# Row-group scores and logits, the attention up-projection whole and first, and five more dummy products before the router

## The diff under test

The block-diagonal key tiles go. Scores multiply 32-row slices (four row groups, each into a bank of its own), logits 64-row slices (two). VectorE makes two copies in place of four for the index keys; the copy of the attention keys moves from VectorE (two, masked) to ScalarE (one). VectorE's `take_low(5)` moves ahead of its second top-k. The heads now lie in the order 0, 2, 4, 6, 1, 3, 5, 7 in the logits. The up-projection of the attention branch is computed whole (8 tiles) before that of the other branch; VectorE merges two tiles at a time, first multiplying with the gate in place. SyncE's waits for four of the first loads change with it. Three dummies are added before the second token tile's transposes, two in their middle.

```diff
-            sp.wait_ge(w_used[slot_of(len(ORDER) + 1)], PRE_LOADS[slot_of(len(ORDER) + 1)])
+            sp.wait_ge(merge_mm, NJ // 2)
             load_down(0, 1)
...
-                group = 512 // keys
                 for m in range(2):
-                    for g in range(4 // group):
-                        last = mm(psum[:, 4 + m * (4 // group) + g, 0:group * keys], iqT[:, m, r * P:(r + 1) * P],
-                                  ikblk[:, g * group:(g + 1) * group, 0:keys], start=True, stop=True)
+                    for g in range(4):
+                        rows = slice(g * ID, (g + 1) * ID)
+                        last = mm(psum[:, 4 + g, m * keys:(m + 1) * keys], iqT[rows, m, r * P:(r + 1) * P],
+                                  ik4[rows, 0:keys], start=True, stop=True)
...
                 for m in range(4):
-                    dst = banks(4, 8)[:, m * 2 * keys:(m + 1) * 2 * keys]
-                    last = mm(dst, qT[:, m, r * P:(r + 1) * P], kblk[:, m, :, 0:keys], start=True, stop=True)
+                    for a in range(2):
+                        rows = slice(a * AD, (a + 1) * AD)
+                        dst = banks(4, 8)[:, (4 * a + m) * keys:(4 * a + m + 1) * keys]
+                        last = mm(dst, qT[rows, m, r * P:(r + 1) * P], kT[rows, m, 0:keys], start=True, stop=True)
...
-            for m in range(4):
-                up(up_a, m, y_a_high, y_a_low)
+            for m in range(NJ):
+                last = up(up_a, m, y_a_high, y_a_low)
+                if m % 2 and m < NJ - 1:
+                    last.then_inc(up_a_mm, 1)
+            last.then_inc(w_used[slot_of(up_a)], 1)
...
             for m in range(NJ):
-                if m >= 4:
-                    pe.wait_ge(merge_ready, m - 3)
-                    last = up(up_a, m, y_a_high, y_a_low)
-                if m == NJ - 1:
-                    last.then_inc(w_used[slot_of(up_a)], 1)
-                up(up_b, m, y_b_high, y_b_low).then_inc(merge_mm, 1)
+                if m % 2 == 0:
+                    pe.wait_ge(up_a_ready, m // 2 + 1)
+                last = up(up_b, m, y_b_high, y_b_low)
+                if m % 2:
+                    last.then_inc(merge_mm, 1)
...
                 for j in range(NJ):
+                    if r == 1 and j == 4:
+                        keep_warm(2, 1)
...
-            keep_warm(2, 1)
+            keep_warm(5, 1)
             h2_transposes(1)
...
             take_high(4)
+            chunk_done(2)
+            f(kT, proj(2).rearrange("p (m t) -> p m t", m=4), ACT.Copy).then_inc(evacuated[0], 1)
             act.wait_ge(score_mm, 2)
...
-            chunk_done(2)
-            for a in range(2):
-                rows = slice(a * AD, (a + 1) * AD)
-                last = v.tensor_copy(kblk[rows, :, a, :], proj(2)[rows, :].rearrange("p (m t) -> p m t", m=4))
-            last.then_inc(evacuated[0], 1)
+            take_low(5)
             top_keys(2, 0, score0, relu0)
-            take_low(5)
...
-                v.tensor_tensor(merge_a, psum[:, m % 4, 0:S], sig_a[:, cols], ALU.mult)
-                link(v.tensor_tensor(merge_b, psum[:, m % 4, S:2 * S], sig_b[:, cols], ALU.mult))
-                v.tensor_tensor(mergedT[:, m, :], merge_a, merge_b, ALU.add).then_inc(merge_ready, 1)
+                v.tensor_tensor(sig_a[:, cols], psum[:, b, :], sig_a[:, cols], ALU.mult).then_inc(up_a_ready, 1)
...
+                link(v.tensor_tensor(merge_b, psum[:, b, :], sig_b[:, cols], ALU.mult))
+                v.tensor_tensor(hT_region[:, cols], merge_b, sig_a[:, cols], ALU.add).then_inc(merge_ready, 1)
```

More of the change, by code:

```diff
@@ L187, in build @@
         qT = qk_region[:, 0:1024].rearrange("p (m t) -> p m t", m=4)
-        kblk = qk_region[:, 1024:3072].rearrange("p (m a t) -> p m a t", m=4, a=2)
+        kT = qk_region[:, 1024:2048].rearrange("p (m t) -> p m t", m=4)
         mixT = qk_region[:, 0:1024].rearrange("p (g t) -> p g t", t=P)
@@ L193, in build @@
         iqT = idx_region[:, 0:512].rearrange("p (m t) -> p m t", m=2)
-        ikblk = idx_region[:, 512:1536].rearrange("p (g t) -> p g t", g=4)
+        ik4 = idx_region[:, 512:512 + S]
         score1, score0 = score[:, 0:S], score[:, S:S + P]
@@ L248, in build @@
         choice_g = work0[:, 256:512].rearrange("p (r k e) -> p r k e", r=NT, k=TOP_K)
-        merge_a, merge_b = work0[:, 0:256], work0[:, 256:512]
+        merge_b = work0[:, 0:512]
         x_in = [sem("x_in0"), sem("x_in1")]
@@ L269, in build @@
             sem("y_a_low_ready"), sem("y_b_high_ready"), sem("y_b_low_ready"))
-        blocks_zero = sem("blocks_zero")
         evacuated = [sem("evacuated0"), sem("evacuated1")]
@@ L285, in build @@
                              "yb_mm", "yb_ready"))
+        up_a_mm, up_a_ready = sem("up_a_mm"), sem("up_a_ready")
         merge_mm, merge_ready, out_mm = sem("merge_mm"), sem("merge_ready"), sem("out_mm")
@@ L390, in _ @@
             load_gu(0, 0, 2)
+            sp.wait_ge(yb_ready, 1)
             load_gu(0, 0, 3)
             load_down(0, 0)
-            sp.wait_ge(w_used[slot_of(len(ORDER) + 1)], PRE_LOADS[slot_of(len(ORDER) + 1)])
+            sp.wait_ge(merge_mm, NJ // 2)
             load_down(0, 1)
             load_gu(1, 1, 0)
-            sp.wait_ge(merge_ready, NJ)
+            sp.wait_ge(merge_ready, NJ // 2)
             load_gu(1, 1, 1)
@@ L550, in values @@
                     cols = slice(h * AD, (h + 1) * AD)
-                    mm(dst[rows, h // 2, :], v_a[:, 0, cols], pT0[:, h, :], start=True, stop=False)
-                    last = mm(dst[rows, h // 2, P:S], v_a[:, 1, cols], pT1[:, h, :], start=False, stop=True)
+                    at = 4 * (h % 2) + h // 2
+                    mm(dst[rows, h // 2, :], v_a[:, 0, cols], pT0[:, at, :], start=True, stop=False)
+                    last = mm(dst[rows, h // 2, P:S], v_a[:, 1, cols], pT1[:, at, :], start=False, stop=True)
                 last.then_inc(ya_mm, 1)
@@ L645, in up @@
                 high, low = split_parts(n, UP_FORM)
-                dst = psum[:, m % 4, (n - len(ORDER)) * S:(n - len(ORDER) + 1) * S]
+                dst = psum[:, m // 2, (m % 2) * S:(m % 2 + 1) * S]
                 cols = slice(m * P, (m + 1) * P)
@@ L689, in _ @@
                 cols = slice(r * D + half * 512, r * D + (half + 1) * 512)
-                first = mm(psum[:, 4 + 2 * r + half, :], ident_r, x_high[:, cols], start=True, stop=False,
-                           skip_group_check=True)
+                mm(psum[:, 4 + 2 * r + half, :], ident_r, x_high[:, cols], start=True, stop=False,
+                   skip_group_check=True)
                 last = mm(psum[:, 4 + 2 * r + half, :], ident_r, x_low[:, cols], start=False, stop=True,
                           skip_group_check=True)
-                if (r, half) == halves[0]:
-                    first.then_inc(w_used[slot_of(up_b)], 1)
             last.then_inc(y_mm, 1)
@@ L722, in _ @@
                             pe.wait_ge(w_loaded[s], 16 * PRE_LOADS[s])
-                        pe.wait_ge(merge_ready, m + 1)
+                        if m % 2 == 0:
+                            pe.wait_ge(merge_ready, m // 2 + 1)
                     last = mm(psum[:, 4 + 2 * r + half, :], mergedT[:, m, r * P:(r + 1) * P],
@@ L896, in _ @@
             take_high(4)
+            chunk_done(2)
+            f(kT, proj(2).rearrange("p (m t) -> p m t", m=4), ACT.Copy).then_inc(evacuated[0], 1)
             act.wait_ge(score_mm, 2)
-            f(work0[:, :], banks(4, 6), ACT.Relu, scale=ID ** -0.5).then_inc(relu_ready, 1)
+            f(work0[:, :].rearrange("p (g k) -> p g k", g=4), psum[:, 4:8, 0:2 * P], ACT.Relu,
+              scale=ID ** -0.5).then_inc(relu_ready, 1)
             take_high(5)
@@ L1071, in _ @@
             chunk_done(0)
-            dve.wait_ge(blocks_zero, 2)
             v.tensor_copy(idx_region[:, 0:512], psum[:, 0, :])
             v.tensor_copy(wT, psum[96:96 + IH, 1, 0:S]).then_inc(wT_ready, 1)
-            for g in range(4):
-                rows = slice(32 * g, 32 * g + 32)
-                v.tensor_copy(ikblk[rows, g, :], psum[32 * (g % 3):32 * (g % 3) + 32, 1, 0:S])
+            v.tensor_copy(ik4[0:96], psum[0:96, 1, 0:S])
+            v.tensor_copy(ik4[96:P], psum[0:ID, 1, 0:S])
             def top_keys(n, r, sc, relu):
@@ L1082, in top_keys @@
                 link(v.tensor_scalar(sc, relu[:, 0, :], w_idx[:, r, 0:1], None, ALU.mult))
-                for h in range(1, IH):
-                    link(v.scalar_tensor_tensor(sc, relu[:, h, :], w_idx[:, r, h:h + 1], sc, ALU.mult, ALU.add))
+                for at in range(1, IH):
+                    h = 4 * (at % 2) + at // 2
+                    link(v.scalar_tensor_tensor(sc, relu[:, at, :], w_idx[:, r, h:h + 1], sc, ALU.mult, ALU.add))
                 own = sc[:, r * P:(r + 1) * P]
@@ L1209, in _ @@
                 dve.wait_ge(evacuated[n], len(ORDER) // 2)
[L1210 to L1214, removed]
-                v.tensor_tensor(merge_a, psum[:, m % 4, 0:S], sig_a[:, cols], ALU.mult)
```

(23 more changed lines are left out.)

## What the kernel has to compute

```python
def block(i):                                   # i: 128 queries
    s_h = jnp.einsum('bqhd,bsd->bqhs', qib, k_idx) * idx_scale      # 8 heads of 32
    score = jnp.einsum('bqhs,bqh->bqs', jax.nn.relu(s_h), wb)
    _, sel = lax.top_k(score, topk)                                 # 64 of up to 256 keys
    logits = jnp.einsum('bqhd,bqkhd->bqhk', qb, k[bidx, sel]) * scale   # 8 heads of 64
    ...
merged = (jax.nn.sigmoid(ga) * (y_a @ w_up_a[l])
          + jax.nn.sigmoid(gb) * (y_b @ w_up_b[l]))
x = x + merged @ w_out[l]
x = x + moe_ffn(rmsnorm(x, norm_ffn[l]), ...)   # router, top 4 of 32 experts, 12 MB of weights each
return rmsnorm(x, norm_final)
```

## The kernel as it stood

| what | value |
|---|---|
| time, median of 3 (range) | 1188.95 us (1187.77 to 1189.21) |
| profiled execution, its own time | 1189.53 us |
| its span | 1187.7 us |
| busy PE, DVE, ACT, POOL | 1147.3, 327.9, 206.1, 30.9 us |
| granted TensorE clock, mean | 0.992 |
| HBM, mean over the span | 373 GB/s |
| 300 to 600 us: PE busy, DMA share, GB/s | 296.08 us, 1.01, 428 |
| chain that ended last, by engine | PE 61%, DMA 32%, DVE 4% |

### Profiler output for the unedited kernel

The page is one execution under the profiler, slowest core; times in us unless marked ns, Lnnn a source line. Parts: engine busy times, 40 slices in busy tenths (PEclk is TensorE's granted clock), DMA queues, the critical chain, the costliest instruction groups (busy, mean ns, idle before and its releaser), DMA issues.

```text
span 1187.7 us, 14555 instructions
## 1 busy us (share of the span) xinstructions
PE 1147.3 (97%) x5886; PEld 505.6 (43%) x5886; DVE 327.9 (28%) x568; ACT 206.1 (17%) x282; POOL 30.9 (3%) x27
## 2 busy tenths in 40 slices
PE   9999999999999999999999999999999999999997
PEld 5788999663333333333333333333333333223322
DVE  5697756332111111221111111111111111111112
ACT  3435433011101010101010101011110101010102
POOL 1050001100000000000000000000000000000000
PEclk9999999989999999999999999999999999999999
DMA  8873336888999999999999999999999999999994
GB/s 285 178 273 127 115 132 250 315 352 340 420 427 430 428 428 429 428 430 427 430 426 431 425 431 427 395 429 428 428 429 429 428 429 429 428 429 428 430 427 189
DMA packets 47628, 443.45 MB, mean 373 GB/s; under 512 B 4440, under 2 KB 8056, under 8 KB 23032
## 3 DMA queue, kind: packets, MB, share of 16 engines
q1 hardware_dynamic: 45832, 439.13, 89.6%
q10 hardware_dynamic: 1776, 4.04, 1.0%
HBM read 441.71 MB, written 1.44 MB: 373 GB/s over the span
## 4 chain that ended last, share of the span: by engine, by line
PE 61%; DMA 32%; DVE 4%; SPq 1%; issue 1%; ACT 1%; POOL 0%; POOLq 0%; DVEq 0%; ACTq 0%
PE psum L792 20%; DMA ring<-in_w_down 17%; PE psum L827 15%; DMA ring<-in_w_gu 13%; PE psum L751 3%; PE psum L766 3%; PE psum L724 2%; DMA ring<-in_w_in 2%; PE psum L467 2%; PE psum L462 2%; PE psum L463 2%; PE psum L803 1%; DVE slot_r L1054 1%; PE psum L570 1%; PE psum L760 1%; PE psum L814 1%
## 5 line engine op out<-in xcount | busy, mean ns | idle before, releaser
L792 PE MATMUL psum<-ring,hg 128*64 128x512 f32 x1280 | 289.5, 594 | 10.3 <-DMA ring<-in_w_gu 9.6
L827 PE MATMUL psum<-ring,hg 128*64 128x512 f32 x1024 | 233.9, 598 | 12.7 <-DMA ring<-in_w_down 12.7
L792 PEld LDWEIGHTS psum<-ring,hg 128*64 128x64 f32 x1280 | 89.9, 137 | 198.9 <-issue 179.1
L1320 DVE TENSOR_SCALAR hg<-psum 128x512 f32<-128x512 f32 x32 | 22.1, 692 | 398.5 <-PE psum L792 398.5
L827 PEld LDWEIGHTS psum<-ring,hg 128*64 128x64 f32 x1024 | 68.0, 136 | 134.0 <-issue 117.5
L990 ACT ACTIVATE hg<-hg 128x512 f32<-128x512 f32 x32 | 20.1, 629 | 415.9 <-DVE hg L1320 415.9
L1314 DVE TENSOR_SCALAR idx_region<-cst,tiny 128x128 f32 x64 | 19.3, 344 | 203.9 <-PE psum L827 202.5
L462 PE MATMUL psum<-hT_r,slot_r 128*128 128x256 f32 x288 | 72.9, 290 | 0.0
L463 PE MATMUL psum<-x_r,slot_r 128*128 128x256 f32 x288 | 71.4, 285 | 0.0
L751 PE MATMUL psum<-work,idx_region 128*64 128x512 f32 x264 | 71.0, 617 | 0.0
L766 PE MATMUL psum<-hg 64*128 64x512 f32 x264 | 65.6, 615 | 0.0
(11 more groups left out here) (252 smaller groups left out, 932.0 us busy)
## 6 DMA issues: line engine op xcount, KB each, us to landing
ring<-in_w_gu SPq DMA_DIRECT2D x80, 2048.0 KB, 26.1
ring<-in_w_down SPq DMA_DIRECT2D x64, 2048.0 KB, 21.9
bias_vb<-in_w_gu SPq DMA_DIRECT2D x16, 2048.0 KB, 24.5
qk_silu<-in_w_gu SPq DMA_DIRECT2D x16, 2048.0 KB, 29.3
sig_ab<-in_w_gu SPq DMA_DIRECT2D x16, 2048.0 KB, 28.0
ring<-in_w_in SPq DMA_DIRECT2D x11, 2048.0 KB, 8.5
ring<-in_w_out SPq DMA_DIRECT2D x2, 2048.0 KB, 14.0
ring<-in_w_up_a SPq DMA_DIRECT2D x1, 2048.0 KB, 8.6
```

Source lines behind the costliest of these rows:

```text
L792: last = mm(psum[half * 64:half * 64 + 64, b, :], xgT_sb[:, a:a + SLOTS], slot_gu(p, c, b, half)[:, jj], start=(j == 0), stop=(j == NJ - 1 ...
L827: last = mm(psum[half * 64:half * 64 + 64, 2, :], actT_sb[:, a:a + SLOTS], slot4(DOWN_HOME[c])[:, k, half * 512:(half + 1) * 512], start=( ...
L1320: v.tensor_scalar(gate_sb, psum[:, 0, :], LIMIT, None, ALU.min).then_inc(gate_ready, 1)
```

## A guess before measuring

Expert weights set the end, so only an earlier start of the expert products counts, with TensorE nearly always busy ahead of it. 4.3 + 1 + 0.5, given as about 5.5 us, led to 1183.5 us, range 1179.5 to 1187.8.

## Measured

The edit hardly moved the run time (-0.47%).

The changed kernel took 1182.15 us (1181.41 to 1183.84, 5 executions) against 1188.76 us (1187.41 to 1189.21, 5 executions) for the one before: ratio 0.9953, 95% interval 0.9942 to 0.9965, some 6.6 us less. The profiled execution took 1181.41 us, its span is 1179.6 us.

A forecast was written before the change was run, and what follows sets the result against it.

The forecast's parts named there:

- the dummies: Before the router: five dummies may shrink the microseconds at clock 0.50 by 0 to 3 us, at a cost of 0.5; 0.5 net.
- the attention part: Logits and scores on TensorE: row groups save 2.6 and 3.9 us, perhaps a little less; 3.5 to 5 remain, 4.3 in the sum.
- The three terms of 4.3, 1 and 0.5 us: Summed gain: 4.3 us at scores and logits, 1 at the attention projection's covered wait, 0.5 before the router; about 5.5.
- What sets the end: Before the expert products: DMA idles with all ten weight homes full; an earlier start, by up to those few microseconds, counts one for one.
- The up-projection: Wait of 1.02 us at 200.54 goes, covered by eight tiles of the attention projection: 1 us.
- VectorE and the new stall: At the logits: VectorE waits some microseconds for a late chunk, gains hardly 1 or 2 us; TensorE stands before the second logits.
- the way to a slower kernel: VectorE waits for the late chunk, top-k queued behind, logits later, standing TensorE's clock dips: 1191 us; slower given 0.07.

## Afterwards

### Why the prediction was right, and where it was not

The forecast was 1183.5 us, 5.5 less than before; the measured time is 1182.15, 6.6 less than the runs of before beside it, so the time and its sign were right. The sum was right in part by luck: the dummies gave more than forecast and the attention part less, and the two errors cancelled. (The three terms of 4.3, 1 and 0.5 us also add up to 5.8 and not to 5.5.)

**What sets the end: right.** It was forecast that whatever lets the expert products start earlier comes off the total one for one. They started 7.9 us earlier in the traces (260.66 instead of 268.53) and it took 918.94 instead of 919.17 us from there to the end.

**The main causes, with their shares of the traces' 8.1 us.** The granted clock before the router, which the five dummies kept at 1.00, 3.35 us; the attention part, where VectorE's fifth subtraction now comes ahead of its second top-k, 2.86; the up-projection, 1.23; the rest is a load that came 0.4 earlier, as it also did in kernels that leave its code as it was, and 0.2 in the experts. The measured medians differ by 6.6 and not 8.1, and one reading of that is the clock: of 24 other executions of the kernel before, twelve had a mean clock of 0.995 or more and a median of 1186.5 us, twelve one of 0.994 or less and 1188.8. The profiled one was of the second kind. A trace of the kernel before with one copy moved to ScalarE shows what the first kind may be: its dip before the router lasted 3 us instead of 10, and the stretch from the output projection to the first expert product took 16.7 us, against 19.25 with the long dip and 15.9 with none.

**The dummies: direction right, size missed.** They were given 0.5 us, a gain of 0 to 3 less a cost of 0.5 (the middle of which is 1.0). They gave 3.35 in the trace. With the five dummies alone on the kernel before the time was 1185.6 us, 2.6 less than before (1188.19), and the stretch from the output projection to the first expert product 15.91 instead of 19.25 us. The change without them took 1185.23 us, the stretch again 19.25. Their cost is about zero: with the up-projection part alone one execution kept its clock without them and took 15.87, against 15.90 in the changed kernel. So they fill TensorE's waits and lengthen nothing that these traces show. All five traces of kernels with them kept the clock before the router; of the five without them one did, one lost it for 3 us and three for 10. Whether they hold it in every execution isn't shown: with 2.6 us of products added ahead of the first logits, two of six executions of the changed kernel took 1184.0 and 1184.8 us at a lower mean clock, the others 1179.4 to 1179.7, and neither of the two was traced.

**The attention part: 4.3 us forecast, 2.9 measured, and for the wrong reason.** The step that failed is "with two heads side by side in row groups the logits should fall to about half (2.6 saved), and with four groups the scores to a quarter (3.9 saved)", taken as the source of the gain. The products did become about that much shorter (the first logits 1.93 us instead of 3.44 with the subtraction put back behind the top-k; the first scores 1.15 us, against 3.70 for padded ones at full clock). But that time is not where the gain came from. The attention part is told here from ScalarE's copy of chunk 3 to the diagonal products of the recurrence: 71.01 us before, 68.15 changed. With VectorE's two moves alone (the key copy to ScalarE, the fifth subtraction ahead of the second top-k), and every padded product kept, it was 67.03, and the kernel took 1184.48 us, 4.0 less than the kernel before beside it (1188.45), as in the trace; the row groups on top of them made this part 1.1 us longer, not shorter. With 2.6 us of useless products put back ahead of the first logits, the changed kernel took 1179.72 us, no more than without; ahead of the first scores, 1180.6. With the subtraction behind the second top-k, where TensorE had to wait for it, the row groups did help: 69.36 us, against 71.04 with padded products.

**VectorE and the new stall: right.** It was forecast that VectorE would wait some microseconds for chunk 5 (3.02), reach the first logits a microsecond or two earlier (2.0 from the copy of chunk 3) and that TensorE would stand before the second logits (3.8). A dip in clock was named only as part of the way to a slower kernel; it came in the faster one. Five microseconds of products behind the stall ran at a granted clock of 0.50, the second logits took 2.08 us against 1.09 at 1.00, and from them to the diagonal products it was 9.47 us, against 7.47 with the padded products and a stall of 1.5 us that kept the clock. That is how shorter products could cost time. It isn't the length of the stall alone: the kernel before lost its clock for some 3 us after one of 1.9 us. The saving was thus taken from TensorE's rows where it should have been worked out from VectorE's.

**Of VectorE's two moves, the key copy alone gave nothing, and the reorder on top of it 4.0 us.** The key copy taken off VectorE by itself brought nothing: 1188.77 us, ratio 1.0009. The next operation of VectorE stood until GpSimd's bias addition was over, 4.66 us for what takes 0.27 or 0.28 when GpSimd is idle. With the reorder, VectorE waits for its load in that time, and the top-k runs after GpSimd is done. Whether the reorder would bring as much with the copy left on VectorE wasn't tried.

**The up-projection: right.** 1 us was forecast from a wait of 1.02 ahead of the second branch's products; it was 1.23, from the last gate sigmoid to the end of the output projection 54.66 instead of 55.89 us, in the whole change as with that part alone.

**What stays open.** Which executions lose the clock without the dummies is not explained by anything these traces show: going by the mean clock, with the up-projection part alone six of ten seem to have kept it, with the change less its dummies none of ten.

### What to carry to other kernels

Before counting products saved, ask which engine the products wait for next: here TensorE's saved time turned into a longer stall and a lower clock, while one reordered subtraction on VectorE, with a copy moved to ScalarE, gave more than the whole of that part's gain. Where work on VectorE is followed by an operation that collides with GpSimd, taking the work away only makes the next one wait; move VectorE's wait for a load into GpSimd's time instead. Five short dummies inside existing waits of TensorE cost nothing that the traces show (15.90 against 15.87 us). Such dummies should be judged over many executions, since a kernel without them can be as fast by luck in any one.

### What the runs showed of the hardware

VectorE and GpSimd stood for each other. A subtraction of 128x4096 with both inputs in SBUF took 4.42 us alone and 5.74 when it began 1.5 us before GpSimd's addition ended (69.36 and 70.83 us in the changed kernel). An operation of 128x128 took 0.27 us when it started behind GpSimd's addition, but 2.17 us in the kernel before and 4.66 with the key copy moved to ScalarE alone: both times until GpSimd was done, at 71.25 and 71.30 us (GpSimd's spans are rough). The Trainium skill, "SBUF — State Buffer", section "Who interferes with whom", says that an operation of VectorE with two SBUF inputs, as the subtraction is, collides with one of GpSimd that reads SBUF, that a `tensor_scalar`, as the small operation is, can collide as well in its modes with two ports, and that there the engine which comes second is blocked for the other's whole instruction; the rows here agree.

Four row groups made the first scores 3.2 times faster (3.70 to 1.15 us at full clock), two made the first logits 1.8 times faster (3.44 to 1.93, with the fifth subtraction behind the second top-k). The Trainium skill, "TensorE: Matmul & The Clock Gate", section "Why this matters for your kernels", has 3.07 times for four groups of 32 rows; this case is close to it.

TensorE's clock fell to 0.50 of 2.4 GHz, that is to 1.2 GHz, in or after stalls of 1.8 us (ahead of the second logits, with three products added before the first), 1.9 us (ahead of chunk 5's low part, in the kernel before), 3.8 us (ahead of the second logits, changed kernel) and 6.5 us (ahead of chunk 5's low part, row groups without the reorder); it stayed at 1.00 after one of 1.5 us. It also fell before the router, where the engine had been idle in short pieces only (from 251 to 254 us it was busy 0.47, 0.66 and 0.71 us of each microsecond in the kernel before). There it stayed low for 10 us, although the engine was fully busy from 254 us on, and that stretch took 3.35 us longer for it; with the key copy moved to ScalarE alone the dip lasted 3 us, and the stretch took 0.8 us longer than without one.
